# Prompt attention from the last row tile to the first, with three compressed tiles placed among the units

**Profile.** The page is one execution under the profiler, slowest core; times in us unless marked ns, Lnnn a source line. Parts: engine busy times, 40 slices in busy tenths (PEclk is TensorE's granted clock), DMA queues, the critical chain, the costliest instruction groups (busy, mean ns, idle before and its releaser), DMA issues. The chain is left out here.

```text
span 2646.5 us, 34083 instructions
## 1 busy us (share of the span) xinstructions
PE 2208.0 (83%) x12473; PEld 1524.4 (58%) x12473; DVE 1328.3 (50%) x2481; ACT 1136.0 (43%) x2224; POOL 212.1 (8%) x279
## 2 busy tenths in 40 slices
PE   4899998999988879948884697698899998768970
PEld 3677776888876756733331487544366665633320
DVE  4766656666646974431111622467645565521115
ACT  5687877777752314310001422156455555200102
POOL 1011110111100000000001000000022220000001
PEclk9999999999988779959997798779899999879985
DMA  7744534444431733089997632100097774379994
GB/s 241 272 189 184 211 156 183 199 195 198 194 106 45 96 113 130 17 342 423 424 426 299 241 102 82 37 1 1 1 352 268 286 262 176 150 326 425 425 393 167
DMA packets 111000, 551.70 MB, mean 208 GB/s; under 512 B 35632, under 2 KB 43824, under 8 KB 75888
## 3 DMA queue, kind: packets, MB, share of 16 engines
q1 hardware_dynamic: 74736, 298.53, 30.0%
q0 software_dynamic: 25808, 228.08, 22.1%
q10 hardware_dynamic: 10320, 23.26, 2.4%
HBM read 506.93 MB, written 46.97 MB: 209 GB/s over the span
## 5 line engine op out<-in xcount | busy, mean ns | idle before, releaser
L1901 ACT COPY cc_rows<-cc_bank 64x512 f32<-64x512 f32 x512 | 297.6, 581 | 167.9 <-PE cc_bank L1806 134.1
L1869 PE MATMUL cc_bank<-cc_hi,cc_w_hi 128*128 128x512 f32 x768 | 330.6, 431 | 3.5 <-ACT cc_hid L1919 3.5
L1869 PE MATMUL cc_bank<-cc_hi,cc_w_lo 128*128 128x512 f32 x768 | 305.4, 398 | 0.0
L1355 PE MATMUL moe_bank<-arena 128*64 128x512 f32 x1024 | 243.0, 629 | 25.7 <-DMA arena<-in_moe_w_gate_up 22.8
L1806 PE MATMUL cc_bank<-all_ident,cc_raw 128*128 128x128 f32 x1024 | 158.3, 279 | 48.3 <-DMA cc_raw<-in_cache_cmp_kv,cc_idx 27.9
L1355 PEld LDWEIGHTS moe_bank<-arena 128*64 128x64 f32 x1024 | 85.8, 145 | 177.6 <-issue 147.2
L1806 PEld LDWEIGHTS cc_bank<-all_ident,cc_raw 128*128 128x128 f32 x1024 | 128.4, 143 | 88.4 <-issue 58.4
L1869 PEld LDWEIGHTS cc_bank<-cc_hi,cc_w_lo 128*128 128x128 f32 x768 | 145.8, 190 | 34.5
L1869 PEld LDWEIGHTS cc_bank<-cc_hi,cc_w_hi 128*128 128x128 f32 x768 | 146.8, 191 | 30.4 <-issue 10.0
L1869 PE MATMUL cc_bank<-cc_lo_b,cc_w_hi 128*128 128x512 f32 x384 | 151.4, 394 | 0.0
L1869 PE MATMUL cc_bank<-cc_lo_a,cc_w_hi 128*128 128x512 f32 x384 | 151.2, 394 | 0.0
(11 more groups left out here) (497 smaller groups left out, 4422.8 us busy)
## 6 DMA issues: line engine op xcount, KB each, us to landing
arena<-in_moe_w_gate_up SPq DMA_DIRECT2D x64, 2048.0 KB, 27.9
arena<-in_moe_w_down SPq DMA_DIRECT2D x64, 1024.0 KB, 30.6
y_rows<-arena ACTq DMA_DIRECT2D x32, 512.0 KB, 9.7
arena<-in_cache_win_kv SPq DMA_DIRECT2D x8, 1024.0 KB
out_s_win<-in_cache_win_kv SPq DMA_DIRECT2D x8, 1008.0 KB
arena<-in_kv_w SPq DMA_DIRECT2D x3, 2048.0 KB, 13.8
y_rows<-cc_hid SPq DMA_DIRECT2D x1, 4352.0 KB, 48.0
arena<-in_b_w_qg SPq DMA_DIRECT2D x1, 4288.0 KB, 24.0
```

The source lines that it names most:

```text
L1355: ins = pe.matmul(BG[q][r, :], xgT[:, k, r], weights.gate_up[j % RING][e][:, k, :], start=(k == 0), stop=(k == KT - 1))
L1869: ins = pe.matmul(BM[n][:, :], w[:, var, sp_, P * m:P * m + P], (lo[r] if x is lo else x[:, r])[:, var, :, :], start=(sp_ == 0 and i == 0) ...
L1901: ins = nc.scalar.copy(dst, src)
```

**Old kernel.**

| what | value |
|---|---|
| time, median of 3 | 2646.32 us |
| time of the profiled execution | 2648.25 us |
| its span | 2646.5 us |
| prompt attention, first to last of its instructions | 1677.6 to 1917.5 us |
| TensorE busy, share of the span | 83% |
| VectorE busy | 50% |
| ScalarE busy | 43% |
| mean granted TensorE clock | 0.903 |

**Task.**

```python
def cmp_attend(q, q_pos, ckv):
    n_cmp = ckv.shape[1]
    c_end = jnp.arange(n_cmp) * CMP_STRIDE + CMP_BLOCK - 1
    mask = (c_end[None, :] <= q_pos[:, None])[None, :, None, None, :]
    s = jnp.einsum('blgnd,bcgd->blgnc', q, ckv[:, :, 0]) * ATTN_SCALE
    p = masked_softmax(s, mask)
    o = jnp.einsum('blgnc,bcgd->blgnd', p.astype(ckv.dtype), ckv[:, :, 1])
    return o, p
...
def nsa_merge(o_cmp, o_slc, o_win, gates, w_o):
    g = gates.astype(o_cmp.dtype)
    o = g[..., 0:1] * o_cmp + g[..., 1:2] * o_slc.astype(o_cmp.dtype) + g[..., 2:3] * o_win.astype(o_cmp.dtype)
```

**Modification.** The tiles are done in the order 3, 2, 1, 0. Only tile 3's compressed branch is done ahead of the units, its scores ahead of the turning of K. Those of tiles 2, 1 and 0 have their scores after units 2, 12 and 20, their softmax steps one and three units later, and their turning in four units from four units later on. Compressed scores now lie in one bank of `psO` (both halves, one after the other) and no longer in `psS`, and the turned ones of the last three in `psO` too. GpSimd's clearing of `qbd` and ScalarE's copy to it come at other units.

```diff
-        units = [(i, gp, br, n) for i in range(4) for gp in range(2) for br in range(2) for n in range(4)]
+        ORDER = (3, 2, 1, 0)
+        units = [(i, gp, br, n) for i in ORDER for gp in range(2) for br in range(2) for n in range(4)]
         NU = len(units)
+        C_AT = (None, 2, 12, 20)
+        c_half = s.sem("c_half")
+
+        def set_at(u):
+
+            for c in range(1, 4):
+                if C_AT[c] + 4 <= u < C_AT[c] + 8:
+                    return c, u - C_AT[c] - 4
+            return None
...
-                pool.wait_ge(pv_done, 12)
+                pool.wait_ge(pv_done, 4)
...
+                def c_scores(c):
+                    i, bank = ORDER[c], psO[c % 2]
+                    if c >= 2:
+                        pe.wait_ge(o_moved, c - 1)
+                    for g2 in range(2):
+                        if g2 == 1:
+                            pe.wait_ge(c_half, c + 1)
+                        for m in range(8):
+                            r = slice(64 * g2, 64 * g2 + 64)
+                            at_ = 256 * g2 + 32 * m
+                            ins = pe.matmul(bank[:, at_:at_ + 31], q[r, m, P * i:P * i + P], ckp[r, m // 4, 0:31],
+                                            start=True, stop=True)
+                        ins.then_inc((c_half, c_full)[g2], 1)
+
+                def c_turn(c, j):
+                    g2, gp = j // 2, j % 2
+                    if j == 0:
+                        pe.wait_ge(c_scaled, c + 1)
+                    if c == 0 and j >= 2:
+                        pe.wait_ge(c_moved_v if j % 2 else c_moved_a, 1)
+                    if c > 0 and j > 0:
+                        pe.wait_ge(c_moved_a if j % 2 else c_moved_v, 2 * c + (j + 1) // 2)
+                    bank = psT[j % 2] if c == 0 else psO[c % 2]
+                    for n in range(4):
+                        ins = pe.transpose(bank[0:31, P * n:P * n + P], pc[:, g2, 4 * gp + n, 0:31], ident[:, :])
+                    ins.then_inc(c_turned, 1)
+
+                c_scores(0)
...
-                    ins = pe.transpose(psO[0][:, 64 * j:64 * j + 64], kv[0:64, 4, 1 + br, P * gp:P * gp + P], ident[0:64, 0:64])
+                    ins = pe.transpose(psO[1][:, 64 * j:64 * j + 64], kv[0:64, 4, 1 + br, P * gp:P * gp + P], ident[0:64, 0:64])
                 ins.then_inc(k_turned, 1)
...
-                def c_scores(i):
-                    if i < 2:
-                        pe.wait_ge(k_moved, 5)
-                    else:
-                        pe.wait_ge(c_exp_in, i - 1)
-                    for m in range(8):
-                        for g2 in range(2):
-                            r = slice(64 * g2, 64 * g2 + 64)
-                            ins = pe.matmul(psS[i % 2][:, g2, 32 * m:32 * m + 31], q[r, m, P * i:P * i + P], ckp[r, m // 4, 0:31],
-                                            start=True, stop=True)
-                    ins.then_inc(c_full, 1)
-
-                def c_turn(i):
-                    pe.wait_ge(c_scaled, i + 1)
-                    for j in range(4):
-                        g2, gp = j // 2, j % 2
-                        if j % 2 == 0 and 4 * i + j >= 2:
-                            pe.wait_ge(c_moved_a, 2 * i + j // 2)
-                        if j % 2 == 1 and 4 * i + j >= 2:
-                            pe.wait_ge(c_moved_v, 2 * i + j // 2)
-                        for n in range(4):
-                            ins = pe.transpose(psT[j % 2][0:31, P * n:P * n + P], pc[:, g2, 4 * gp + n, 0:31], ident[:, :])
-                        ins.then_inc(c_turned, 1)
-
-                c_scores(0)
-                c_scores(1)
-                for i in range(4):
-                    if i + 2 < 4:
-                        c_scores(i + 2)
-                    c_turn(i)
...
                     i, gp, br, _ = units[4 * grp]
-                    job = 2 * i + gp
+                    job = grp // 2
                     bank = psO[job % 2]
                     if br == 0:
+                        pe.wait_ge(c_moved_a, 2 * min(job, 3) + 2)
+                        pe.wait_ge(c_moved_v, 2 * min(job, 3) + 2)
                         if job >= 2:
...
-                pe.wait_ge(c_moved_a, 8)
-                pe.wait_ge(c_moved_v, 8)
                 pe.wait_ge(halves, 2)
+                pe.wait_ge(k_moved, 5)
                 scores(0)
                 scores(1)
+                for j in range(4):
+                    c_turn(0, j)
+                pe.wait_ge(c_moved_a, 2)
+                pe.wait_ge(c_moved_v, 2)
                 for u in range(NU):
                     if u + 2 < NU:
                         scores(u + 2)
                     turn_p(u)
                     if u % 4 == 0 and u >= 4:
                         outputs(u // 4 - 1)
+                    if u in C_AT:
+                        c_scores(C_AT.index(u))
+                    if set_at(u) is not None:
+                        c_turn(*set_at(u))
                 outputs(NU // 4 - 1)
+
+            def move_c(copy, c, j):
+
+                bank = psT[j % 2] if c == 0 else psO[c % 2]
+                return copy(pcT[0:31, ORDER[c], j // 2, j % 2, :], bank[0:31, :])
...
-                for i in range(4):
-                    act.wait_ge(c_exp_in, i + 1)
+
+                def c_exponential(c):
+                    act.wait_ge(c_exp_in, c + 1)
                     nc.scalar.activation(pc[:, :, :, 0:31], pc[:, :, :, 0:31], ACT.Exp).then_inc(c_exp, 1)
-                    for j in (0, 2):
-                        act.wait_ge(c_turned, 4 * i + j + 1)
-                        nc.scalar.copy(pcT[0:31, i, j // 2, j % 2, :], psT[j % 2][0:31, :]).then_inc(c_moved_a, 1)
+
+                def c_set(c, j):
+                    act.wait_ge(c_turned, 4 * c + j + 1)
+                    move_c(nc.scalar.copy, c, j).then_inc(c_moved_a, 1)
+
+                c_exponential(0)
+                c_set(0, 0)
+                c_set(0, 2)
...
-                    if u == NU - 8:
+                    if u - 2 in C_AT:
+                        c_exponential(C_AT.index(u - 2))
+                    s_ = set_at(u - 1)
+                    if s_ is not None and s_[1] % 2 == 0:
+                        c_set(*s_)
+                    if u == 30:
...
-                for j in range(4):
-                    v.wait_ge(k_turned, j + 1)
-                    v.tensor_copy(kt[:, j // 2, j % 2, :], psS[j // 2][:, j % 2, :]).then_inc(k_moved, 1)
-                v.wait_ge(k_turned, 5)
-                v.tensor_copy(kt_s.rearrange("p a b t -> p (a b t)"), psO[0][:, 0:256]).then_inc(k_moved, 1)
...
-                for i in range(4):
-                    v.wait_ge(c_full, i + 1)
-                    if i >= 1:
-                        v.wait_ge(c_turned, 4 * i)
+                def c_shift(c):
+                    i = ORDER[c]
+                    v.wait_ge(c_full, c + 1)
+                    if c >= 1:
+                        v.wait_ge(c_turned, 4 * c)
                     pc31 = pc[:, :, :, 0:31]
-                    src = psS[i % 2][:, :, 0:256].rearrange("p e (m c) -> p e m c", m=8)[:, :, :, 0:31]
+                    src = psO[c % 2][:, :].rearrange("p (e m c) -> p e m c", e=2, m=8)[:, :, :, 0:31]
                     link(v.tensor_tensor(pc31, src, masked(cma, i), ALU.add))
                     link(v.tensor_reduce(mc, pc31, AX, ALU.max))
                     v.tensor_tensor(pc31, pc31, bc(mc.unsqueeze(3), [P, 2, 8, 31]), ALU.subtract).then_inc(c_exp_in, 1)
-                    v.wait_ge(c_exp, i + 1)
+
+                def c_scale(c):
+                    i = ORDER[c]
+                    pc31 = pc[:, :, :, 0:31]
+                    v.wait_ge(c_exp, c + 1)
...
-                    for j in (1, 3):
-                        v.wait_ge(c_turned, 4 * i + j + 1)
-                        v.tensor_copy(pcT[0:31, i, j // 2, j % 2, :], psT[j % 2][0:31, :]).then_inc(c_moved_v, 1)
+
+                def c_set(c, j):
+                    v.wait_ge(c_turned, 4 * c + j + 1)
+                    move_c(v.tensor_copy, c, j).then_inc(c_moved_v, 1)
+
+                c_shift(0)
+                for j in range(4):
+                    v.wait_ge(k_turned, j + 1)
+                    v.tensor_copy(kt[:, j // 2, j % 2, :], psS[j // 2][:, j % 2, :]).then_inc(k_moved, 1)
+                v.wait_ge(k_turned, 5)
+                v.tensor_copy(kt_s.rearrange("p a b t -> p (a b t)"), psO[1][:, 0:256]).then_inc(k_moved, 1)
+                c_scale(0)
...
                 top(0)
+                c_set(0, 1)
                 top(1)
+                c_set(0, 3)
                 for u in range(NU):
                     normalise(u)
                     if u + 2 < NU:
                         top(u + 2)
                     turned_out(v, v.tensor_copy, u, 1)
+                    if u - 1 in C_AT:
+                        c_shift(C_AT.index(u - 1))
+                    if u - 3 in C_AT:
+                        c_scale(C_AT.index(u - 3))
+                    s_ = set_at(u)
```

(13 more changed lines are left out.)

**Predicted.** The prediction took the compressed branch as a serial chain across VectorE, ScalarE and TensorE, and the wide units as VectorE-bound; -28 + 14 - 6 + 2 = -18 us gave 2628 us, range 2616 to 2639.

**After the run.** The kernel needs nearly the same time, 0.35% more.

The changed kernel takes 2656.81 us (median of ten runs, 2653.25 to 2661.71) beside 2646.78 us before (ten runs, 2645.62 to 2652.2). The ratio is 1.0035, with a 95% interval of 1.0025 to 1.0044: about 9 us slower, where 18 us faster was forecast. The profiled execution took 2658.64 us, with a span of 2656.8 us.

A forecast was written before the change was run, and what follows sets the result against it.

The forecast's parts named there:

- 28 us saved ahead of the units: Before the units: K's turning and one compressed tile, partly overlapped, take some 20 us where the old prologue took 48.
- 14 us given back in them: Among the units: three moved tiles put 19 us on VectorE, about 6.3 us each, of which 14 us add.
- 6 us saved at the end: Stage end: last outputs, 6.65 us before, take about a quarter with one key block; the last chain is narrower too.
- 2 us lost to the clock: In the units: wide ones meeting the low clock cost more, narrow ones at the end less; net loss 2 us.
- 5 us taken to hide: Among the units: moved VectorE work hides where VectorE waits for TensorE, so 14 of 19 us add.
- a low clock at the start of the first wide tile: First units, now wide: TensorE's low clock costs more per unit but may end sooner; called the uncertain term.
- some 6 us to be won by narrow tiles at full clock: Narrow units, now last: at full clock they would be bound by VectorE, some 6 us shorter.
- The slower scores: Tile 3's compressed scores ahead of the units: two halves with a wait between, perhaps 2 us slower.
- The way to no gain that the forecast named: First wide tile: low clock makes 16 units some 25 us longer, all 19 us VectorE add; about 2655 us; slower overall 0.03.

**Why the prediction was wrong.**

The forecast was 2628 us: 28 us saved ahead of the units, 14 us given back in them, 6 us saved at the end, 2 us lost to the clock. Measured were 2656.81 us against 2646.78.

**The main cause.** The three tiles of compressed work placed among the units (a unit is one branch for two heads of one row tile) lengthened the two row tiles around them, 3 and 2, by 48.5 us (105.4 us before, 153.9 after), more than the 34.2 us saved ahead of the units and the 8.6 us saved at the end. With the placing kept and the tiles put back in their old order, the kernel was slower still, 2660.1 us; with the new order and no placing it took 2647.7 us, the time of before.

**Ahead of the units: right, and undersized.** The stretch from the first instruction to the first unit's maximum went from 48.9 to 14.7 us, 34 us less for the 28 forecast. One compressed tile did overlap with the turning of K.

**The work among the units: 14 us forecast, 48.5 measured. This is the step that failed**, in two ways. The forecast was VectorE's work alone, 6.3 us a tile and 19 us for three (by its instructions in the old trace it is 6.0 us a tile), less 5 us taken to hide.

First, it was said that the placed work hides where VectorE waits for TensorE, and TensorE's share was left out of the sum. On balance nothing hid. TensorE's scores of a placed tile take nearly 4 us in its own queue, ahead of the next unit's scores, with VectorE standing (once for 9.14 us, where the same group's outputs had held it up for 3.74 us before). VectorE's shift and scaling come in its own queue ahead of the next unit's scaling, with TensorE standing (1.74 and 3.02 us). The waits that were to take up the work exist, but on one engine they end just where the placed work of that engine begins. At a full clock all the way, with matmuls of about the same length in place of the placed scores and TensorE's waits filled with matmuls whose results nobody reads, the two tiles still took 138.0 us against 105.5 with the new order alone: 10.8 us per placed tile, what the old chain took for one (10 to 11 us). The filling did not make this longer by much: in the first placed tile TensorE's next work began 0.1 to 0.3 us behind it. Cutting both parts down agrees: one matmul for eight in the scores brought 12.8 us, seven of nine softmax steps left out 22.0 us, both 38.4 us. That is 3.6 us more than their sum, so neither lay in the shadow of the other.

Second, the clock. The forecast looked for a low clock at the start of the first wide tile and gave the clock 2 us, net of some 6 us to be won by narrow tiles at full clock; with the order alone tile 3 ran at 0.99, and its first maximum came only 3.2 us later than that of the old kernel's first tile. The low clock came from the placed work: 0.87 and 0.84 in tiles 3 and 2, where the order alone had 0.99 and 1.00. Of the two levels, 1.2 and 2.4 GHz, the outputs of a group took 3.65 us at the higher, and 6.02 us after TensorE had stood 3.02 us for VectorE. Putting dense matmuls whose results nobody reads into those waits, with nothing left out, took the kernel from 2656.8 to 2641.6 us, with the clock at 0.93 and 0.97. With the thin score matmuls of 31 columns made dense as well, the clock was 1.00 and the two tiles were 16 us shorter than in the changed kernel, though the kernel as a whole was no faster for it (2642.5 us). So about a third of the 48.5 us was clock, and by the times of whole kernels the waits account for it. The Trainium skill, "TensorE: Matmul & The Clock Gate", section "HAM oscillation — how this bites in real kernels", tells of a kernel that pays the return of the clock anew at each pause between bursts of matmuls; this trace agrees, with three placed tiles and a low clock at each, though its pauses are waits for VectorE of 1.7 to 3.3 us and the page's are waits for DMA.

**The slower scores: seen, and taken for small.** The forecast gave perhaps 2 us to the two halves coming one after the other. Before, three tiles' scores took 8.65 us at a granted clock of 0.62, or 2.9 us a tile, with the halves in two banks and interleaved; now one tile alone takes 7.26 us at 0.50, and about 4 us at 1.00. The change put both halves into one bank with a wait between them. The wait itself is small: the weight loads stand 0.17 us for it in the rows behind unit 12. The rest goes with the halves no longer interleaved and in one bank instead of two. The Trainium skill, "TensorEngine Tiling (Array Packing)", section "Gotcha 1: PSUM Pressure", has it that "different row tiles cannot access same PSUM bank simultaneously". No run here tried both halves at once in one bank, so that the wait was needed isn't shown.

**The end: right.** From the last maximum to the last instruction it went from 15.4 to 6.8 us, 8.6 us less for the 6 forecast. But the narrow tiles, expected to be shorter at a full clock, ran at 0.91 and took 72.7 us for 70.2 before, and the order by itself is worth nothing here: 1.0002 (0.9992 to 1.0012).

**The way to no gain that the forecast named** (a low clock through the first wide tile and all of VectorE's work added) gave 2655 us, near the time measured, but by luck: the low clock came behind the placed work and not from the start, and TensorE's part was missing from it.

**What to carry to other kernels.**

Work moved from a serial stretch into a pipelined one gained nothing here, because it did not fall into the waits of the engines that did it: look at which instruction each wait precedes, not at the busy share. Placing the work ahead of that instruction is what this suggests; no run here tried it. With the old order and the placing kept, VectorE was busy for only 49% of tile 0's stretch, and a placed tile still cost 16 us. Count the moved work once for each engine whose queue it enters and, where TensorE then waits, count what it does at half clock behind the wait; filling those waits is a quick test of that part.

**What was unexpected of the hardware.**

Six waits of 1.7 to 3.3 us in which TensorE stood for VectorE, between stretches in which it was busy, were each soon followed by a stretch at half clock. With one matmul in place of eight for the placed scores it stood 2.55 us and then took 6.10 us for a group's outputs; in the changed kernel with that wait filled with matmuls they took 3.65 us. Adding 36 matmuls that do nothing made the kernel 0.6% faster (2656.8 to 2641.6 us).

The clock also fell with no wait of more than 1 us before it: behind the 31-column matmuls it was 0.50 for 4.8 us in which TensorE was busy all the time, and with dense matmuls of about the same length in their place the next scores came at full clock (1.13 us, where three quarters of them had taken 2.05). What this is worth in time is not settled: the dense ones brought 4.7 us by themselves, barely clear of the scatter, and nothing once the waits were filled (2642.5 us for 2641.6).
